# mLSTM stage: a gate block beside the rows' recurrences, gate rows in four column groups, context exponentials from PSUM, joint denominators

**Profiler page.** The page is one execution under the profiler, slowest core; times in us unless marked ns, Lnnn a source line. Parts: engine busy times, 40 slices in busy tenths (PEclk is TensorE's granted clock), DMA queues, the critical chain, the costliest instruction groups (busy, mean ns, idle before and its releaser), DMA issues. The chain is left out here.

```text
span 2390.1 us, 26905 instructions
## 1 busy us (share of the span) xinstructions
PE 2090.6 (87%) x11050; PEld 1379.9 (58%) x11050; DVE 809.1 (34%) x1712; ACT 361.4 (15%) x602; POOL 141.7 (6%) x209
## 2 busy tenths in 40 slices
PE   6988998985899978888888899779999899888876
PEld 3477467642688864455555476546888545444433
DVE  4267157376744122111111124675111321111102
ACT  1122023001211021111111121102120211000001
POOL 0004004100100000000000010013000100000000
PEclk9999999996999989999999999889999899889888
DMA  8340250222077338999999932100434689999993
GB/s 319 106 176 1 84 210 1 79 107 106 1 281 281 122 111 373 428 431 430 431 430 430 420 116 101 71 1 13 158 106 158 267 360 429 429 429 430 429 429 160
DMA packets 112076, 564.16 MB, mean 236 GB/s; under 512 B 11037, under 2 KB 17889, under 8 KB 86885
## 3 DMA queue, kind: packets, MB, share of 16 engines
q1 hardware_dynamic: 111566, 562.56, 58.3%
q10 hardware_dynamic: 407, 0.13, 0.0%
HBM read 561.62 MB, written 1.05 MB: 235 GB/s over the span
## 5 line engine op out<-in xcount | busy, mean ns | idle before, releaser
L652 PE MATMUL ps<-arena 128*128 128x256 f32 (+1 forms) x2304 | 637.8, 438 | 27.0 <-PEq L336 15.3
L652 PEld LDWEIGHTS ps<-arena 128*128 128x128 f32 x2304 | 439.9, 192 | 216.0 <-issue 165.7
L2729 PE MATMUL ps<-arena 128*32 128x512 f32 x1024 | 139.3, 666 | 36.2 <-DMA arena<-in_w_e_up 32.0
L1790 PE MATMUL ps<-arena 128*32 128x512 f32 x1024 | 124.7, 603 | 9.1 <-issue 9.0
L2003 PE MATMUL ps<-arena 128*128 128x256 f32 (+1 forms) x448 | 127.5, 445 | 3.4 <-DMA arena<-in_w_in 1.8
L1832 PE MATMUL ps<-arena 128*128 128x256 f32 x512 | 128.6, 407 | 0.7 <-ACT arena L1880 0.7
L592 DVE SCALAR_TENSOR_TENSOR arena<-arena 128x512 f32<-128x512 f32 x168 | 123.8, 751 | 4.6
L1832 PEld LDWEIGHTS ps<-arena 128*128 128x128 f32 x512 | 102.2, 205 | 16.3 <-ACT arena L1880 1.6
L2003 PEld LDWEIGHTS ps<-arena 128*128 128x128 f32 x448 | 85.1, 191 | 44.8 <-issue 33.3
L2729 PEld LDWEIGHTS ps<-arena 128*32 128x32 f32 x1024 | 29.4, 116 | 123.3 <-issue 86.5
L1823 PE MATMUL ps<-arena 128*32 128x512 f32 x512 | 68.2, 603 | 32.0 <-ACT arena L1880 22.6
(11 more groups left out here) (447 smaller groups left out, 2446.9 us busy)
## 6 DMA issues: line engine op xcount, KB each, us to landing
arena<-in_w_gate SPq DMA_DIRECT2D x34, 2048.0 KB, 25.4
arena<-in_w_in SPq DMA_DIRECT2D x33, 2048.0 KB, 7.7
arena<-in_w_up SPq DMA_DIRECT2D x33, 2048.0 KB, 27.2
arena<-in_w_down SPq DMA_DIRECT2D x32, 2048.0 KB, 23.2
arena<-in_w_e_gate SPq DMA_DIRECT2D x32, 2048.0 KB, 28.9
arena<-in_w_e_up SPq DMA_DIRECT2D x32, 2048.0 KB, 25.1
arena<-in_w_e_down SPq DMA_DIRECT2D x32, 2048.0 KB, 32.6
arena<-in_w_ada SPq DMA_DIRECT2D x12, 2048.0 KB, 9.2
```

Of the source, the lines that this page charges most:

```text
L652: ins = pe.matmul(self.ps[:, n % NBANK, 0:cols], lhsT(w, k), rhs(w, k), start=k == 0, stop=k == kt - 1)
L1790: ins = pe.matmul(ps[q * CAP:(q + 1) * CAP, bank, :], x[:, 2 * q + i, :], mat(b, w)[:, 2 * q + i, :], start=i == 0, stop=i == 1, skip_grou ...
L2729: ins = pe.matmul(ps[q * CAP:(q + 1) * CAP, n, :], xe[e // pair % 2][:, 4 * h + q, e % pair * CAP:(e % pair + 1) * CAP], mat(b)[:, q, n * ...
```

**Old kernel.**

| what | value |
|---|---|
| time, median of 3 runs | 2391.97 us (2391.73 to 2397.2) |
| the profiled execution's own time | 2391.9 us |
| its span in the profile | 2390.1 us |
| TensorE busy with matmuls (PE) | 2090.6 us, 87% |
| VectorE (DVE) / ScalarE (ACT) / GpSimd (POOL) busy | 809.1 / 361.4 / 141.7 us |
| PE idle before the transposes of the rows (L1213, 588.12 us) | 19.83 us |
| window 605 to 640 us (units): PE / DVE busy, granted clock | 30.19 / 25.72 of 35.00 us, 0.95 |
| window 645 to 765 us (gates in merge1): PE / DVE busy, granted clock, DMA share | 118.62 / 56.21 of 120.00 us, 1.00, 0.68 |
| window 900 to 1340 us (experts): PE busy, granted clock, DMA share | 389.67 of 440.00 us, 0.97, 1.00 |

**Reference program.**

```python
b = jnp.cumsum(fc, axis=-1)                     # log forget gates
d = b[..., :, None] - b[..., None, :] + ic[..., None, :]   # masked
m_t = jnp.maximum(jnp.max(d, axis=-1), g)       # g = b + m_st
p = jnp.exp(d - m_t[..., None]) * jnp.einsum('bhtk,bhsk->bhts', qc, kc)
den = jnp.sum(p, axis=-1) + inter * jnp.einsum('bhtk,bhk->bht', qc, n_st)
h = num / jnp.maximum(jnp.abs(den), jnp.exp(-m_t))[..., None]
```

**Modification.** The first of the eight gate blocks is multiplied in `mlstm`, in the block of the rows' recurrences, into PSUM banks 6 and 7; ScalarE copies the result out in the block that turns the rows, and applies SiLU in `merge1`, which has 7 gate blocks left. The ring's order follows: the first gate block has no modulation block behind it, and the last one has two. The four matmuls that split the gate rows write four groups of 32 output partitions of one bank instead of four banks. In the units the exponentials of the two context chunks are taken by ScalarE from PSUM with the column as bias, and only the other two chunks go through VectorE's add and minimum. The denominators of both chunks of an output are computed together.

```diff
@@ -308,7 +308,9 @@
                 self.ends[f"hgrn{half}"] = R.plan(mixed([b for o in (O_HFF, O_HFB, O_HI, O_HQ)
                                                          for b in col_blocks(w1, o + c, 512)]))
             self.ends["mlstm"] = R.plan(mixed(col_blocks(w1, O_MQ, 2048)))
-            self.ends["gates1"] = R.plan(mixed(col_blocks(w1, O_GA, 1024) + col_blocks(w1, O_GB, 3072)))
+            gate_blocks = col_blocks(w1, O_GA, 1024) + col_blocks(w1, O_GB, 3072)
+            self.ends["gates1"] = R.plan(gate_blocks[:1] + mixed(gate_blocks[1:]) + mods[:1])
+            del mods[:1]
             self.ends["merge1"] = R.plan(col_blocks(d["w_branch_a"], 0, D) + col_blocks(d["w_branch_b"], 0, D)
                                          + col_blocks(d["w_out"], 0, D))
             self.ends["experts1"] = R.plan([whole_block(d["w_gate"][0]), whole_block(d["w_up"][0]), whole_block(d["w_gate"][1])])
@@ -1118,7 +1120,8 @@
             @block.tensor
             def _(pe):
                 for g in range(4):
-                    ins = pe.matmul(ps[0:4, g, :], self.ident[0:16, 4 * g:4 * g + 4], mif[0:16, :], start=True, stop=True)
+                    ins = pe.matmul(ps[32 * g:32 * g + 4, 0, :], self.ident[0:16, 4 * g:4 * g + 4], mif[0:16, :], start=True, stop=True,
+                                    skip_group_check=True)
                 ins.then_inc(row_made, 1)
 
             @block.vector
@@ -1126,9 +1129,9 @@
                 dve.wait_ge(row_made, 1)
                 for which, g in ((0, 0), (1, 2)):
                     dst = self.ml_rows[which]
-                    dve.tensor_copy(dst[0:4, 0, :], ps[0:4, g, :])
+                    dve.tensor_copy(dst[0:4, 0, :], ps[32 * g:32 * g + 4, 0, :])
                     for a in (0, CTX):
-                        dve.tensor_copy(dst[0:4, 1, a:a + SEQ], ps[0:4, g + 1, a:a + SEQ][:, ::-1])
+                        dve.tensor_copy(dst[0:4, 1, a:a + SEQ], ps[32 * g + 32:32 * g + 36, 0, a:a + SEQ][:, ::-1])
 
 
     def mlstm(self):
@@ -1145,6 +1148,8 @@
         natem = A.take(2, SEQ)
         mask = A.take(2, 2, SEQ)
         small = A.take(4)
+        self.early_gates = Arena(self.arena_t, self.ml_rows_end - 6 * 2 * TOK - 4 * SEQ, self.ml_rows_end - 6 * 2 * TOK).take(4, SEQ)
+        assert A.at >= self.ml_rows_end >= self.ml_area + 4 * 4 * SEQ + 4 * SEQ + 6 * 2 * TOK
         S = lambda name: self.sem("ml_" + name)
         sv, sa = S("vector_rows"), S("scalar_rows")
         rowsin, turned, mset = S("rows4_loaded"), S("turned"), S("masks_set")
@@ -1154,6 +1159,16 @@
             def _(sp):
                 sp.dma_start(rows4[0:4], d["k_rows4"].rearrange("p (a b) -> p a b", b=P)).then_inc(rowsin, 16)
                 sp.wait_ge(rowsin, 16)
+
+            @block.tensor
+            def _(pe):
+
+                w, used = self.ring.take(pe)
+                for t in range(4):
+                    for k in range(KT):
+                        pe.matmul(ps[:, 6 + t // 2, t % 2 * SEQ:(t % 2 + 1) * SEQ], w[:, k, t * P:(t + 1) * P], self.hT[:, k, CTX:TOK],
+                                  start=k == 0, stop=k == KT - 1)
+                pe.drain().then_inc(used, 1)
 
             @block.gpsimd
             def _(pool):
@@ -1216,6 +1231,11 @@
                         ins = pe.transpose(ps[:, 0, 4 * i:4 * i + 4], natem[0:4, dr, c * P:(c + 1) * P], self.ident[0:4, 0:4])
                 ins.then_inc(turned, 1)
 
+            @block.scalar
+            def _(act):
+                for i in range(2):
+                    act.activation(self.early_gates[:, 2 * i:2 * i + 2, :], ps[:, 6 + i, :].rearrange("p (k t) -> p k t", k=2), ACT.Copy)
+
             @block.vector
             def _(dve):
                 dve.wait_ge(turned, 1)
@@ -1233,7 +1253,7 @@
                 def arguments(u):
                     h, dr = units[u]
                     if u >= 2:
-                        pe.wait_ge(argd, u - 1)
+                        pe.wait_ge(exped, u - 1)
                     pe.matmul(ps[:, u % 2, 0:SEQ], rows4[0:4, h, :], natmu[0:4, dr, :], start=True, stop=True).then_inc(bmade, 1)
                     if dr == 0:
                         if h >= 2:
@@ -1249,7 +1269,7 @@
                     pe.wait_ge(pmask, u + 1)
                     for c in range(2):
                         if u >= 1:
-                            pe.wait_ge(nkept, 2 * u - 1 + c)
+                            pe.wait_ge(nkept, 2 * u)
                         use = tiles[dr, c]
                         for i in use:
                             ins = pe.matmul(ps[:, 6 + c, 0:ML_DV + 1], Pm[u % 2][:, i, c * P:(c + 1) * P], V[:, i, h, :],
@@ -1263,9 +1283,14 @@
 
             @block.scalar
             def _(act):
+
                 for u in range(8):
+                    h, dr = units[u]
                     act.wait_ge(argd, u + 1)
-                    act.activation(arg[u % 2], arg[u % 2], ACT.Exp).then_inc(exped, 1)
+                    for c in range(2):
+                        i = (dr * NC + c) * 4 + h
+                        act.activation(arg[u % 2][:, c, :], ps[:, u % 2, 0:SEQ], ACT.Exp, bias=cols[:, i:i + 1])
+                    act.activation(arg[u % 2][:, 2:4, :], arg[u % 2][:, 2:4, :], ACT.Exp).then_inc(exped, 1)
 
             @block.gpsimd
             def _(pool):
@@ -1277,29 +1302,29 @@
             def _(dve):
                 def outputs(u):
                     h, dr = units[u]
+                    dve.wait_ge(nmade, 2 * u + 2)
+                    em = cols[:, 32 + dr * 8:40 + dr * 8].rearrange("p (c h) -> p c h", h=4)[:, :, h:h + 1]
+                    den, s, n = ps[:, 6:8, ML_DV:ML_DV + 1], small[:, 0:2].unsqueeze(2), 3 * u
+                    dve.scalar_tensor_tensor(s, den, -1.0, em, ALU.mult, ALU.max).then_inc(vd, 1)
+                    dve.wait_ge(vd, n + 1)
+                    dve.tensor_tensor(s, s, den, ALU.max).then_inc(vd, 1)
+                    dve.wait_ge(vd, n + 2)
+                    dve.reciprocal(s, s).then_inc(vd, 1)
+                    dve.wait_ge(vd, n + 3)
                     for c in range(2):
-                        dve.wait_ge(nmade, 2 * u + c + 1)
-                        num, n = ps[:, 6 + c, :], 3 * (2 * u + c)
-                        em = cols[:, 32 + (dr * 2 + c) * 4 + h:33 + (dr * 2 + c) * 4 + h]
-                        den, s = num[:, ML_DV:ML_DV + 1], small[:, c:c + 1]
-                        dve.scalar_tensor_tensor(s, den, -1.0, em, ALU.mult, ALU.max).then_inc(vd, 1)
-                        dve.wait_ge(vd, n + 1)
-                        dve.tensor_tensor(s, s, den, ALU.max).then_inc(vd, 1)
-                        dve.wait_ge(vd, n + 2)
-                        dve.reciprocal(s, s).then_inc(vd, 1)
-                        dve.wait_ge(vd, n + 3)
+                        num = ps[:, 6 + c, 0:ML_DV]
                         r = self.r_all[:, c, h * ML_DV:(h + 1) * ML_DV]
                         if dr == 0:
-                            ins = dve.tensor_scalar(r, num[:, 0:ML_DV], small[:, c:c + 1], None, ALU.mult)
+                            ins = dve.tensor_scalar(r, num, small[:, c:c + 1], None, ALU.mult)
                         else:
-                            ins = dve.scalar_tensor_tensor(r, num[:, 0:ML_DV], small[:, c:c + 1], r, ALU.mult, ALU.add)
+                            ins = dve.scalar_tensor_tensor(r, num, small[:, c:c + 1], r, ALU.mult, ALU.add)
                         ins.then_inc(nkept, 1)
                 for u in range(8):
                     h, dr = units[u]
                     dve.wait_ge(bmade, u + 1)
                     if u >= 2:
                         dve.wait_ge(pmade, u - 1)
-                    for c in range(NC):
+                    for c in range(2, NC):
                         i = (dr * NC + c) * 4 + h
                         ins = dve.tensor_scalar(arg[u % 2][:, c, :], ps[:, u % 2, 0:SEQ], cols[:, i:i + 1], 0.0, ALU.add, ALU.min)
                     ins.then_inc(argd, 1)
@@ -1333,7 +1358,9 @@
 
             @block.tensor
             def _(pe):
-                self.products(pe, [self.feature_tiles(hT, CTX, TOK)] * 8, made, freed, mods=8)
+                self.products(pe, [self.feature_tiles(hT, CTX, TOK)] * 7, made, freed, mods=7)
+                self.mod_at.append(self.ring.pass_by())
+                self.mod_fold(pe)
                 self.mod_fold(pe)
 
             @block.scalar
@@ -1345,9 +1372,11 @@
                 for i in range(2):
                     act.wait_ge(meaned, i + 1)
                     act.activation(ss[i], ss[i], ACT.Sqrt).then_inc(rooted, 1)
-                for t in range(32):
+                for k in range(4):
+                    act.activation(gates[0][:, k, :], self.early_gates[:, k, :], ACT.Silu, bias=self.P_("b_ga")[:, k:k + 1])
+                for t in range(28):
                     act.wait_ge(made, t + 1)
-                    g, k = divmod(t, 8)
+                    g, k = divmod(t + 4, 8)
```

**Forecast.** Stages run serially between barriers; VectorE's chain paces the unit loop until TensorE holds back every second unit. Terms of minus 5.2, plus 0.8, minus 2, minus 5, minus 15, plus 7.3, plus 1.4 gave minus 17.7: 2374 us, range 2366 to 2383.

**Effect.** The edit saved 0.76% of the run time.

The changed kernel takes 2377.3 us (median of 5 runs, 2371.05 to 2379.02) against 2391.97 (5 runs, 2385.07 to 2397.2). The ratio is 0.9924 with a 95% interval of 0.9906 to 0.9941, that is 14 to 22 us less; the medians lie 14.7 us apart.

The account below looks back on a forecast made before the run.

Parts of the forecast that it names:

- The row split, minus 5.2: Before the recurrences: four row matmuls of 6.98 us, run side by side in column groups, would take 1.8; minus 5.2 us.
- The gate block's overhang beside the recurrences, plus 0.8: In the recurrences' block: starting at half clock, the gate block takes 16.5 us against the rows' 16; plus 0.8 us.
- Full clock for the units, minus 2: At the units' start: gate block leaves TensorE at full clock; first numerators took 4.99 us, later ones 3.30; minus 2 us.
- A shorter loop of the units, minus 5: Unit loop: shorter VectorE chain until TensorE holds back every second unit; 0.7 us a unit, minus 5 us.
- One block less in merge1, minus 15: In merge1's gates: one gate block of 14.06 us and its fold go; minus 15 us.
- a bare eighth sum, plus 7.3: End of merge1's gates: eighth modulation sum, its buffer free only after the sixth fold, stands bare, then a fold; plus 7.3 us.
- A return at half clock after the wait, plus 1.4: After the bare eighth sum in merge1: TensorE waits there and probably returns at half clock; plus 1.4 us.
- The rival: TensorE at half clock through the gate block, 28 us instead of 16.5, units gaining nothing; about 2393 us, no separate chance given.
- The other half of that rival: In the unit loop: TensorE binds it, so the loop gains nothing from the edits; no separate chance given.

**Why the forecast of 2374 us came out near the measured 2377.3.**

The main cause of the gain is the gate block that moved beside the recurrences, together with the order of the ring that came with it. It cost the recurrences nothing (16.47 us before and after, 15.87 of TensorE's work inside them), and merge1's gates went from 120.74 to 112.96 us. With the block put back alone, the kernel took 2386.96 us, 9.7 more. With the row split put back alone it took 4.4 more, with the old units put back alone 3.8 more.

Point by point, as the forecast added it up:

- The row split, minus 5.2: the four matmuls went from 6.98 to 1.89 us, the stretch up to the recurrences from 10.34 to 5.59, so minus 4.75. Both times are at a granted clock of 0.50. The Trainium skill, "TensorEngine Tiling (Array Packing)", Theoretical Speedup, gives up to 4 times for a small dimension of at most 32; the trace agrees with 3.7.
- The gate block's overhang beside the recurrences, plus 0.8: none in the changed kernel, 0.8 in the run with the split in four banks. It sits at the limit: at a granted clock of 0.89 the block took 15.87 us beside 16.47 of recurrences, at 0.83 it took 16.87.
- Full clock for the units, minus 2: the size came, but not where the forecast put it, and that is luck. Up to VectorE's first product with the scores the units took 3.00 us instead of 4.80, and the turning of the rows 0.53 less, as the first arguments and scores ran fast (0.67 and 1.99 us for 1.19 and 3.56). The forecast had worked its 2 us out from the first numerators, and these took 4.99 us, as without the gate block: TensorE waited 2.24 us for the masked weights before them and did not keep the full clock. Nor is the gain safe: with the old units behind the early block the last numerators took 4.99 us too, and the stretch was 53.36 us, no shorter than the 52.94 of before.
- A shorter loop of the units, minus 5: this is the step that failed, by its size. Behind the first product the units lost 2.0 us. The steady pace came near: 10.5 us for a pair of units (600.46 to 610.97) instead of 11.7, so 0.6 a unit for the 0.7 counted. But it paid only from the third unit to the eighth (26.58 us instead of 29.28, minus 2.7). Ahead of that 0.1 was gained, and behind the eighth unit's product 0.8 was lost (8.42 us instead of 7.64): joint denominators free both banks of numerators only at the end of an output, so that the last numerators started 2.86 us after that product instead of 2.45, and merge1's first block 5.56 us after their start instead of 5.19. In the loop, too, TensorE waited 1.02 us for an output in every second unit, which the forecast did not have; that VectorE is held back in every second unit, as it said, shows in a wait of 0.69 us for the numerators. With the gate block back in merge1 the changed units took 26.59 and 8.42 us for the same two parts, so this gain does not hang on the early block. Either edit of the units alone brought the pair to 10.8 or 10.6 us.
- One block less in merge1, minus 15, and a bare eighth sum, plus 7.3: minus 7.78 measured for minus 7.7. Part of that fit is luck: in four other kernels with the same merge1 the stretch took 114.64 to 114.66 us, 6.1 less than before, since TensorE's first two blocks took 29.92 us there and 28.23 in the changed kernel's profile. The reason given for the bare sum, the accumulator that the sixth fold frees late, was the last to end, but worth only 1.36 us: the seventh sum ended at 738.98, because its weights had landed no earlier than 732.98, and the eighth could not have begun before that. The bare sum is no loss that the ring's older order would have saved: with a modulation block ahead of merge1's first gate block it was gone, but the kernel took 2385.32 us, 8.0 more, since the ring then stood still at the stage's start, and merge1's gates took 121.59 us. Seven blocks in the old order cost as much as eight.
- A return at half clock after the wait, plus 1.4: the turning of the branches grew by 0.5, but the products behind it ran 2.94 us faster in that profile. That was no effect of the change: in six kernels with the same code there these products' first two blocks took 29.92 to 31.29 us.

The forecast's sum, minus 17.7, thus lies close to the 14.7 us between the medians although the loop was counted 3.0 us too high: of the 2.2 us that it added for the overhang and for the return at half clock, only 0.5 came. The stretches that the change touches lost 16.3 us in the profiles (4.75, 0.53, 3.80 and 7.78, less 0.52), 1.7 of them by merge1's quick first blocks. That profile's whole 20.9 contains 2.9 and 3.6 us of faster unchanged stretches, less 1.5 and 0.4 of slower ones. The rival, TensorE at half clock through the whole gate block (28 us), did not come about: the clock in that stretch was 0.89. The other half of that rival, a loop of units that gains nothing because TensorE binds it, did not come about either: the loop became 2.0 us shorter.

**What to carry to other kernels.**

Work for an idle engine is worth what its old place gives back, and that depends on the order of the transfers: the same early block saved 6.1 to 7.8 us of merge1 with its buffer reloaded by the next gate block, and nothing with a modulation block in between that a busy engine had to use first. Before moving a block, follow each ring buffer to the instruction that frees it. And where two edits shorten a chain that a second engine limits just below, expect one of them to bring most of what both bring (0.9 and 1.1 of 1.2 us a pair of units here).

**What the runs showed of the hardware.**

That the times here vary without an order in the gaps agrees with it in kind; their size, up to 3.1 us for the same instructions, is what these profiles show. A difference of 3 us in one stretch of one profile therefore proves nothing of an edit.
